# A fused two-block transformer kernel: its SBUF buffers laid out in another order

### What does this kernel compute?

```python
def swiglu(h, w13, w2):
    g, u = jnp.split(jnp.einsum('bsd,df->bsf', h, w13), 2, axis=-1)
    return jnp.einsum('bsf,fd->bsd', jax.nn.silu(g) * u, w2)      # width 2816

def first_block(x, c, ...):
    mod = silu(c) @ w_ada + b_ada                                # 9 vectors of 1024
    h = modulate(x, norm_w[0], mod[0, 0], mod[0, 1])             # RMS norm, scale, shift
    x = x + 0.5 * mod[0, 2] * swiglu(h, w13[0], w2[0])
    h = modulate(x, norm_w[1], mod[1, 0], mod[1, 1])
    x = x + mod[1, 2] * hybrid_mixer(h, ...)                     # attention, convolution, gates
    h = modulate(x, norm_w[2], mod[2, 0], mod[2, 1])
    return x + 0.5 * mod[2, 2] * swiglu(h, w13[1], w2[1])

def second_block(x, c, ctx, ...):
    # layer 0: h of x and of a context of 256 tokens; gated linear recurrence over
    # 16 heads in both directions, readout, projection (hgrn_mixer)
    # layer 1: u, z = split(h @ w_in); FFT over tokens and channels in 8 groups,
    # times silu(z), projection (fourier_mixer)
    return rms_norm_2(x, final_g)

def reference(...):
    return second_block(first_block(x, c, ...), c_2, ctx_2, ...)
```

### What was edited?

A tensor gets its address from the order in which it is declared; buffers declared in a `with ExitStack()` that has ended give their place to the next. All declarations move into one list, and no other statement changes. Bytes for each partition, from the shapes:

| | before, from | after, from |
|---|---|---|
| raw (12 KB) | 0 | behind the shared area, 168,096 |
| wh, wl (12 KB each) | 12 KB, 24 KB | 0, 12 KB |
| xT and its aliases (16 KB) | 36 KB | behind raw |
| hH, hL (16 KB each) | 52 KB, 68 KB | 24 KB, 40 KB |
| sq, acc, rs, cols (1144 bytes), cst, small columns, nt | 84 KB | at the top |
| shared area (27688 floats) | some 44 KB above 56 KB, behind nt | 56 KB |

```diff
-        raw = sb("raw", [P, RING, D])
         wh = sb("wh", [P, RING, D], F32R)
         wl = sb("wl", [P, RING, D], F32R)
+        with ExitStack() as ph:
+            cin = sb("cin", [P, 2, D], F32, ph)
+            cxT = sb("cxT", [P, KD, TC], F32, ph)
+            cxsq = sb("cxsq", [P, 2, TC], F32, ph)
+            cxacc = sb("cxacc", [P, TC], F32, ph)
+            cxrs = sb("cxrs", [P, TC], F32, ph)
+            cxgain = sb("cxgain", [P, 8], F32, ph)
+        hH = sb("hH", [P, KD, T], F32R)
+        hL = sb("hL", [P, KD, T], F32R)
+        with ExitStack() as ph:
+            sH = sb("sH", [P, KF, T], F32R, ph)
+            sL = sb("sL", [P, KF, T], F32R, ph)
+            araw = sb("araw", [P, ADA_RING, D], F32, ph)
+            aacc = sb("aacc", [P, D], F32, ph)
+        with ExitStack() as ph:
+            under = sb("under", [P, 2, KF, T], F32, ph)
+            hcH = sb("hcH", [P, KD, TC], F32R, ph)
+            hcL = sb("hcL", [P, KD, TC], F32R, ph)
+            y5H = sb("y5H", [P, 1, T], F32R, ph)
+            y5L = sb("y5L", [P, 1, T], F32R, ph)
+
+        with ExitStack() as ph:
+            xin = sb("xin", [P, 4, D], F32, ph)
+            praw = sb("praw", [P, 16, D], F32, ph)
+            prow = sb("prow", [P, 2, T], F32, ph)
+            cwide = sb("cwide", [P, KD, 32], F32, ph)
+            pick_row = sb("pick_row", [P, 2], F32, ph)
...
+        with ExitStack() as ph:
+            vT = sb("vT", [P, 4, T], F32, ph)
+            oaH = sb("oaH", [P, 4, T], F32R, ph)
+            oaL = sb("oaL", [P, 4, T], F32R, ph)
+            ocH = sb("ocH", [P, 4, T], F32R, ph)
+            ocL = sb("ocL", [P, 4, T], F32R, ph)
+            with ExitStack() as p2:
+                m1 = sb("m1", [P, KD, T], F32, p2)
+            with ExitStack() as p2:
+                m1_free = sb("m1_free", [P, 2, T], F32, p2)
+                cosT = sb("cosT", [P, T], F32, p2)
+                sinT = sb("sinT", [P, T], F32, p2)
+                csq = sb("csq", [P, 2, T], F32, p2)
+                cy = sb("cy", [P, T], F32, p2)
+                cu = sb("cu", [P, T + 2], F32, p2)
+            m1_end = sb("m1_end", [P, KD * T + 2], F32, ph)
+            with ExitStack() as p2:
+                qT = sb("qT", [P, HEADS, T], F32, p2)
+                kT = sb("kT", [P, HEADS, T], F32, p2)
+                with ExitStack() as p3:
+                    c32 = sb("c32", [P, 4, T], F32, p3)
+                    cH = sb("cH", [P, 3, T], F32R, p3)
+                    cL = sb("cL", [P, 3, T], F32R, p3)
+                with ExitStack() as p3:
+                    pr = sb("pr", [P, 2, 1280], F32, p3)
+                    pt = sb("pt", [P, 2, 1280], F32, p3)
+                    st = sb("st", [P, 2, 16], F32, p3)
+            with ExitStack() as p2:
+                mH = sb("mH", [P, KD, T], F32R, p2)
+                mL = sb("mL", [P, KD, T], F32R, p2)
+        with ExitStack() as ph:
+            with ExitStack() as p2:
+                mask32 = sb("mask32", [P, NL + 1, P], I32, p2)
+            y4H = sb("y4H", [P, 1, T], F32R, ph)
+            y4L = sb("y4L", [P, 1, T], F32R, ph)
+            mask = sb("mask", [P, NL + 1, P], U8, ph)
+            lbc = sb("lbc", [P, 3, 32], F32, ph)
+            sg_f = sb("sg_f", [P, 2, W], F32, ph)
+            XL = sb("XL", [P, 2, W], F32, ph)
+            XR = sb("XR", [P, 2, W], F32, ph)
+            fp = sb("fp", [P, 2, 2 * W], F32, ph)
+            kd = sb("kd", [P, T], F32, ph)
+            KQ = sb("KQ", [P, 2, 2, T], F32, ph)
+            scT = sb("scT", [P, T], F32, ph)
+            khT = sb("khT", [P, 2, 5, P], F32, ph)
+            stS = sb("stS", [P, 2, 4, P], F32, ph)
+            q32 = sb("q32", [P, T], F32, ph)
+            v32 = sb("v32", [P, W], F32, ph)
+            vt6 = sb("vt6", [P, 6, P], F32, ph)
+            zs = sb("zs", [P, T], F32, ph)
+            y32 = sb("y32", [P, T], F32, ph)
+            y0H = sb("y0H", [P, 4, T], F32R, ph)
+            y0L = sb("y0L", [P, 4, T], F32R, ph)
+            y_end = sb("y_end", [P, 2432], U8, ph)
+            gate_two = sb("gate_two", [P, 2, P], F32, ph)
+        with ExitStack() as ph:
+            tsH = sb("tsH", [P, 4, TC], F32R, ph)
+            xr = sb("xr", [P, 4, D], F32, ph)
+            with ExitStack() as p2:
+                xfH = sb("xfH", [P, 4, D], F32R, p2)
+                xfL = sb("xfL", [P, 4, D], F32R, p2)
+            with ExitStack() as p2:
+                aL = sb("aL", [P, 2, T], F32R, p2)
+                qs = sb("qs", [P, 1 + TC], F32, p2)
+                ds = sb("ds", [P, 2, 1 + TC], F32, p2)
+                fy = sb("fy", [P, 2, T], F32, p2)
+                fyH = sb("fyH", [P, 2, 2, T], F32R, p2)
+                fyL = sb("fyL", [P, 2, 2, T], F32R, p2)
+                final_row = sb("final_row", [P, D], F32, p2)
+            xf_end = sb("xf_end", [P, 8, D], F32, ph)
+            fz_first = sb("fz_first", [P, 3, 2, T], F32, ph)
+            tsL = sb("tsL", [P, 4, TC], F32R, ph)
+            tcH = sb("tcH", [P, N_TC], F32R, ph)
+            tcL = sb("tcL", [P, N_TC], F32R, ph)
+            shT = sb("shT", [P, 8], F32, ph)
+            dc = sb("dc", [P, 8], F32, ph)
+            rsT = sb("rsT", [P, 32], F32, ph)
+            ssq = sb("ssq", [P, 8], F32, ph)
+            rsF = sb("rsF", [P, 8], F32, ph)
+            with ExitStack() as p2:
+                xout = sb("xout", [P, 4, D], F32, p2)
+            with ExitStack() as p2:
+                hfH = sb("hfH", [P, KD, T], F32R, p2)
+                hfL = sb("hfL", [P, KD, T], F32R, p2)
+            with ExitStack() as p2:
+                xs = sb("xs", [P, 2, D], F32, p2)
+                traw = sb("traw", [P, 4 * TC + N_TC], F32, p2)
+        shared_end = sb("shared_end", [P, 27688])
+
+        raw = sb("raw", [P, RING, D])
         with ExitStack() as ph:
             xT = sb("xT", [P, KD, T], F32, ph)
         with ExitStack() as ph:
@@ -102,15 +220,6 @@
             fd = sb("fd", [P, 2, T], F32, ph)
             aH = sb("aH", [P, 2, T], F32R, ph)
         xT_end = sb("xT_end", [P, KD, T])
-        with ExitStack() as ph:
-            cin = sb("cin", [P, 2, D], F32, ph)
-            cxT = sb("cxT", [P, KD, TC], F32, ph)
-            cxsq = sb("cxsq", [P, 2, TC], F32, ph)
-            cxacc = sb("cxacc", [P, TC], F32, ph)
-            cxrs = sb("cxrs", [P, TC], F32, ph)
-            cxgain = sb("cxgain", [P, 8], F32, ph)
-        hH = sb("hH", [P, KD, T], F32R)
-        hL = sb("hL", [P, KD, T], F32R)
         sq = sb("sq", [P, T])
         acc = sb("acc", [P, T])
         rs = sb("rs", [P, T])
...
```

More of the change, by code:

```diff
@@ L113, in build @@
         hL = sb("hL", [P, KD, T], F32R)
[L114 to L126, removed]
         with ExitStack() as ph:
@@ L146, in build @@
             pick_row = sb("pick_row", [P, 2], F32, ph)
+        W = T + TC
+        NL = len(LEVELS)
+        with ExitStack() as ph:
[28 more added lines that the diff above has]
+                mL = sb("mL", [P, KD, T], F32R, p2)
@@ new lines, in build @@
+        shared_end = sb("shared_end", [P, 27688])
+        raw = sb("raw", [P, RING, D])
+        with ExitStack() as ph:
+            xT = sb("xT", [P, KD, T], F32, ph)
+        with ExitStack() as ph:
+            xfold = sb("xfold", [P, 4, D], F32, ph)
+        with ExitStack() as ph:
+            fz_late = sb("fz_late", [P, 1, 2, T], F32, ph)
+            us = sb("us", [P, T], F32, ph)
+            fd = sb("fd", [P, 2, T], F32, ph)
+            aH = sb("aH", [P, 2, T], F32R, ph)
+        xT_end = sb("xT_end", [P, KD, T])
@@ new lines, in build @@
+        sq = sb("sq", [P, T])
+        acc = sb("acc", [P, T])
+        rs = sb("rs", [P, T])
+        cols = sb("cols", [P, N_COLS])
+        cst = sb("cst", [P, len(CONST), P])
+        mod = cols[:, COLS["bias"][0]:COLS["bias"][0] + 8 * N_VEC]
+        cact = sb("cact", [P, 24])
+        coef = sb("coef", [P, 8])
+        gain = sb("gain", [P, 8])
+        red = sb("red", [P, 8])
+        epsc = sb("epsc", [P, 1])
+        nt = sb("nt", [P, 2, T])
+        sil, s32 = nt[:, 0, :], nt[:, 1, :]
@@ L631, in build @@
         CB = (0, 1)
[L634 to L664, removed]
+        crs = nt
         c_sq = sem("c_sq")
@@ L1285, in build @@
         F_AT = [2 * W - (2 * W >> l) for l in range(NL + 1)]
[L1286 to L1314, removed]
+        MERGED = [KQ[:, 0, :, :], KQ[:, 1, :, :], nt[:, :, :]]
+        GATE = [cst[:, 2 + n, :] for n in range(6)] + [gate_two[:, n, :] for n in range(2)]
+        Y_HI = [y0H[:, n, :] for n in range(4)] + [y4H[:, 0, :], y5H[:, 0, :]]
+        Y_LO = [y0L[:, n, :] for n in range(4)] + [y4L[:, 0, :], y5L[:, 0, :]]
         s_mask = sem("s_mask")
@@ L2007, in hg_pool @@
                 step_pool(pool, n)
[L2012 to L2043, removed]
         gate_row = nt[:, :, :].rearrange("p a t -> p (a t)")
```

### What did one profiled run look like?

How to read it: one execution, slowest core, us unless ns; L and a number is a source line. 1 busy time by engine, 2 the same in 40 slices (tenths; PEclk the granted TensorE clock), 3 DMA queues, 4 the chain that set the end, 5 groups by cost and what they waited for, 6 DMA issues and landing times. The chain is left out here.

```text
span 2309.6 us, 38565 instructions
## 1 busy us (share of the span) xinstructions
PE 2267.1 (98%) x14922; PEld 1856.0 (80%) x14922; DVE 1463.3 (63%) x1982; ACT 929.7 (40%) x1523; POOL 414.3 (18%) x516
## 2 busy tenths in 40 slices
PE   7999999999999999999999999999999999999998
PEld 5788888677788788887888888888888887787887
DVE  5666644656444766644566677766667668757767
ACT  4222222644433322223344454444444455542224
POOL 0111100000000111100033344333333334101102
PEclk9999999999999999999999999999999999999999
DMA  8766643221122566632221111211111111122222
GB/s 304 236 223 214 208 137 101 78 82 65 64 91 100 195 228 213 216 130 92 92 82 56 56 56 54 67 65 56 65 56 56 65 56 64 62 85 92 88 92 73
DMA packets 70334, 254.92 MB, mean 110 GB/s; under 512 B 7601, under 2 KB 7857, under 8 KB 70193
## 3 DMA queue, kind: packets, MB, share of 16 engines
q1 hardware_dynamic: 52048, 186.82, 23.9%
q0 software_dynamic: 18144, 66.08, 8.5%
HBM read 250.77 MB, written 2.10 MB: 109 GB/s over the span
## 5 line engine op out<-in xcount | busy, mean ns | idle before, releaser
L217 DVE TENSOR_TENSOR wl<-raw,wh 128x1024 fp32r<-128x1024 f32 x331 | 419.3, 1267 | 423.4 <-ACT wh L212 418.5
L221 PE MATMUL ps<-hH,wh 128*128 128x512 f32 x1640 | 656.8, 400 | 4.1 <-issue 2.3
L223 PE MATMUL ps<-hH,wl 128*128 128x512 f32 x1640 | 639.9, 390 | 0.0
L222 PE MATMUL ps<-hL,wh 128*128 128x512 f32 x1640 | 639.1, 390 | 0.0
L212 ACT ACTIVATE wh<-raw 128x1024 fp32r<-128x1024 f32 x331 | 348.1, 1052 | 237.5 <-PE ps L223 232.6
L221 PEld LDWEIGHTS ps<-hH,wh 128*128 128x128 f32 x1640 | 307.9, 188 | 72.2 <-issue 9.7
L223 PEld LDWEIGHTS ps<-hH,wl 128*128 128x128 f32 x1640 | 307.9, 188 | 66.4
L222 PEld LDWEIGHTS ps<-hL,wh 128*128 128x128 f32 x1640 | 308.3, 188 | 63.4 <-issue 3.3
L1998 POOL TENSOR_TENSOR XR<-XR,fp 128x512 f32<-128x512 f32 x112 | 147.3, 1315 | 526.1 <-ACT KQ L1678 468.6
L614 POOL DMA_DIRECT2D araw<-in_ada x120 | 63.9, 532 | 839.2 <-ACT rs L277 343.9
L223 PE MATMUL ps<-sH,wl 128*128 128x512 f32 x352 | 140.3, 398 | 0.0
(11 more groups left out here) (402 smaller groups left out, 3648.6 us busy)
## 6 DMA issues: line engine op xcount, KB each, us to landing
raw<-in_ws SPq DMA_DIRECT2D x331, 512.0 KB, 3.5
araw<-in_ada POOLq DMA_DIRECT2D x120, 512.0 KB, 4.9
praw<-in_ada SPq DMA_DIRECT2D x8, 1024.0 KB, 16.5
xin<-in_x SPq DMA_DIRECT2D x2, 1024.0 KB, 7.3
out_x<-xout SPq DMA_DIRECT2D x3, 512.0 KB, 2.7
cin<-in_ctx POOLq DMA_DIRECT2D x1, 1024.0 KB, 5.2
mask<-in_mask POOLq DMA_DIRECT2D x1, 512.0 KB, 3.8
traw<-in_dfts POOLq DMA_DIRECT2D x1, 512.0 KB, 3.7
```

The lines of the kernel that those rows point to most:

```text
L217: dve.tensor_tensor(wl[:, j, :], raw[:, j, :], wh[:, j, :].bitcast(F32), ALU.subtract).then_inc(lo_ready, 1)
L221: pe.matmul(o, a_hi, b_hi, start=start, stop=False, **kw)
L222: pe.matmul(o, a_hi, b_lo, start=False, stop=False, **kw)
L223: return pe.matmul(o, a_lo, b_hi, start=False, stop=stop, **kw)
```

### How fast was the old version?

| | |
|---|---|
| time, median of 3 runs | 2311.22 us (2310.82 to 2311.42) |
| profiled execution | 2311.59 us, its span 2309.6 us |
| granted TensorE clock | 0.998 |
| PE busy | 2267.1 us, 98%, 14922 matmuls |
| PEld (weight loads) busy | 1856.0 us, 80% |
| DVE / ACT / POOL busy | 1463.3 / 929.7 / 414.3 us |
| DMA | 254.92 MB, mean 110 GB/s |
| chain of work that ended last | PE 12% of the span, DVE 1%, all others 0% |

### What happened to the run time?

About level: a run takes 0.46% less time than it did.

The kernel after takes 2300.71 us, the median of five runs (2300.37 to 2300.97), against 2311.22 us before; the ratio is 0.9954, with a 95% interval of 0.9941 to 0.9966. That is 10.5 us less. The profiled execution has a span of 2299.0 us, 10.6 us less than before.

A forecast was written before the change was run, and what follows sets the result against it. The prediction took TensorE to bound the kernel. It counted 2592 products x 6.5 ns = 16.8 us, took 12 us of gain and charged nothing for weight transfers, giving 2299 us, with a range of 2291 to 2312 us.

The forecast's parts named there:

- What bounds the kernel: Whole kernel: TensorE is busy 2267.1 of 2309.6 us, so only a changed matmul cost can move the time.
- Reading the price from the trace before: Starts within one stretch: 0.226 us apart on hH and hL, 0.233 us on cH and cL; 6.5 ns for each matmul.
- alignment as the cause: Shared area: moving from an odd offset to 56 KB, a multiple of 2 KB, gives its first buffers the faster cadence.
- the products that it named: Products on sH, sL, hfH, hfL, fyH, fyL, y, m, attention and convolution outputs: 2592 x 6.5 ns = 16.8 us.
- The allowance of 4.8 us: Shared area: some of cH, m, hfH, y, behind odd sizes, may keep a part; 16.8 us was taken as 12 us.
- The danger that it named: Transfers into raw, or scratch and constant reads, get slower and weights arrive late: 2318 us; slower by over 0.2% had 0.08.

### Why was the prediction right, and where it wasn't?

The forecast was 2299 us and faster; 2300.71 us was measured, 10.5 us less than 2311.22 us.

**The main cause.** A matmul of 512 float32 columns, fed with new weights each time, starts every 226.7 ns when its weights and its columns begin at the same offset within 256 bytes, and about every 233 ns where they don't (means of 232.2 to 234.3 ns by the distance, but 229.3 ns at 64 bytes). In the kernel before, the ring of weight halves was at offset 128 and the shared area at 224. The new layout puts the shared area at 128 too, and 1728 products (1056 on the feed-forward's hidden halves, 384 on the Fourier mixer's normed input, 192 on the attention and convolution outputs, 96 on two of the six readout buffers) turned fast: 1728 x 6.7 ns = 11.6 us. With 160 unused bytes ahead of the shared area, and nothing else, the kernel before took 2300.93 us, so neither the new order nor the shared area's move down by 44 KB has a part that can be seen.

**What bounds the kernel.** The forecast said that TensorE bounds the kernel, that only the cost of a matmul could move the time, and that all of it would show. That held: PE's busy time fell by 9.9 us and the span by 10.6, and the stretches without a product that turned fast each changed by 0.1 to 0.8 us.

**Reading the price from the trace before.** The forecast took 6.5 ns for each product from two cadences in one stretch of the timeline. That was the right size: the second matrix product of the feed-forward has starts 0.2336 us apart before and 0.2269 us after, 6.7 ns.

**The step that failed: alignment as the cause.** The forecast took it that the products on hH are fast because those buffers begin at a multiple of 2 KB, and that the shared area would come to one. Neither is so. A reserved block puts every buffer 16,512 bytes further up, and hH and the new shared area both begin 128 bytes past a multiple of 2 KB. What counts is the offset of the columns against the weights'. With the shared area at a multiple of 256 bytes and the weights at 128, the products on it turned slow and the kernel took 2307.25 us; with everything moved by 128 bytes together, it took 2300.1 us and all stayed fast; with the weights alone moved by 128 bytes, the products on hH turned slow as well and it took 2326.96 us. The forecast came out by luck in this step: the new layout happens to meet the true rule for two thirds of the products that it named (1728 of 2592).

**The terms of the sum.** The forecast counted 2592 products, 16.8 us, and took 12 us, since buffers behind odd sizes might stay slow. 1728 turned fast. The feed-forward (1056), the Fourier input (384) and the attention and convolution outputs (192) came as counted. Of the 384 of the recurrence's readout only 96 did, as four of its six buffers lie at offset 0 beside weights at 128. The 192 on the merged branches of the mixer stayed at 233.3 ns, at offset 160, as did the 384 products that take not their columns but their weights from the Fourier spectrum, at 192 against columns at 128. The allowance of 4.8 us for such buffers stands in the place of 864 products, 5.8 us.

**The danger that it named.** Weights that arrive late because raw and the scratch moved to the top, with an end at 2318 us, didn't come: the transfers into raw land after 3.5 us in both kernels, and TensorE's time without a matmul was 2309.6 - 2267.1 = 42.5 us before and 2299.0 - 2257.2 = 41.8 us after.

**What the Trainium skill says beside this.** In the Trainium skill, the section "Operand start alignment" of "SBUF — State Buffer" asks only that an operand start at a multiple of its element size, and says of this that it is about legality, not speed. The runs here agree with both halves: operands at any multiple of 32 bytes were taken, and their offsets were worth 26 us between two layouts. The Trainium skill's section "Wait — 56ns, not 53.3ns?" of "TensorE: Matmul & The Clock Gate" has 215.7 ns from start to start for 512 columns at the higher clock, in back-to-back matmuls. Here, with a load of 128x128 weights for each, no long stretch was under 226.7 ns at a granted clock of 0.998 of 2.4 GHz; the measurement decides.

### What carries over to other kernels?

Where a TensorE-bound kernel runs one instruction shape at two cadences, 226.7 and 233.3 ns here, put the operands' addresses beside the cadences before anything else is looked at. Give the weights and the columns of the large float32 products the same offset within 256 bytes; 160 unused bytes were worth 11.0 us of 2311.91 here. And a buffer of an odd size (286 columns of 4 bytes, 8 floats, 4098 floats) moves the offset of all that is declared behind it, so an unrelated edit can give or take such a gain.

### What did the runs show of the hardware that wasn't expected?

- The cadence of 512-column float32 products depends on the distance between two read operands, modulo 256 bytes, and not on the address of either. A distance of 0 gave 226.7 ns at offsets 0 and 128. Where the columns lie 64 bytes behind the weights (modulo 256) the mean of the single steps was 229.3 ns, at 128 bytes 232.2 to 233.0 ns, at 32, 96, 192 and 224 bytes 233.2 to 233.4 ns, and at 160 bytes 234.2 to 234.3 ns, in groups of over 150 steps. Distances that aren't a multiple of 32 were not tried.
- Products of 256 columns don't follow this rule. Those on the context's normed input, with the weights at 128, had a mean cadence of 122.6 ns with their columns at 224 and with them at 128. At a distance of 128 bytes they were faster and not slower: 118.9 and 118.8 ns in two kernels, against 119.5 to 119.7 ns in the five others (steps under 200 ns).
- At equal offsets of 128, the products on hH and hL (the normed input) have a mean of 227.1 ns in the first up product and of 230.2 ns in the recurrence, where small matmuls stand between them. Without single steps of over 300 ns it is 227.0 and 228.4 ns. What costs the rest wasn't followed, and neither was the part of the chip in which the two operands meet.
